# Expert weights: 19 lasting slots, refills in two halves, gather and scatter at other places

## What was changed

The once-used slots `BESIDE` and `SPREAD` go, so 20 slots hold the first 20 tiles; `AHEAD` holds tile 19; the 19 refilled slots are the same. Tiles 20 to 191 are all loaded in two transfers of 512 KB, rows of 4 KB in each partition, the first when TensorE has used half of the tile before in the slot and the second when it has used the rest; before, tiles 24 to 191 were loaded in one transfer with rows of 8 KB. The order of the two tiles of a pair of transfers is first halves, then second halves. `rope` is no longer stored and read back. On TensorE, half of the scatter stands between gate and up columns and half behind the up columns, in every pair, and the gather stands between the two groups of down columns. By the cyclic order of the slots, `KEPT` held tile 173 last; now it holds tile 190.

```diff
-AHEAD, BESIDE, SPREAD, KEPT = range(R + RX, R + RX + 4)
-FIRST_SLOTS = (R + 5, R + 3, R + 2, 0, 1, 2, 3, 4, 5, AHEAD, R, R + 1, 6, 7, 8, 9, 10, R + 4, 11, BESIDE, SPREAD, KEPT)
-ONCE = {3: SPREAD, 6: AHEAD, 7: BESIDE}
+AHEAD, KEPT = R + RX, R + RX + 1
+FIRST_SLOTS = (R + 5, R + 3, R + 2, 0, 1, 2, 3, 4, 5, AHEAD, R, R + 1, 6, 7, 8, 9, 10, R + 4, 11, KEPT)
+ONCE = {19: AHEAD}
 EARLY = len(FIRST_SLOTS)
+BY_HALVES = range(EARLY, 192)
...
-    return {3: 4, 7: 2, EARLY: 2, EARLY + 1: 2}.get(t - T_EXP, 1)
+    return 2 if t - T_EXP in BY_HALVES else 1
...
-    for h in range(2):
-        for ex in range(2):
-            t = T_EXP + EARLY + ex
-            if h:
-                slot_free(sp, g, t)
-            else:
-                sp.wait_ge(g.s["half_used"], 2)
-            sp.dma_start(g.ring[SLOT[t]][:, h * D:(h + 1) * D], w[t][:, h * D:(h + 1) * D]).then_inc(g.slot_filled[SLOT[t]], 16)
-    for t in range(T_EXP + EARLY + 2, T_LAYERS):
+        sp.dma_start(g.ring[SLOT[t]][:, :], w[t]).then_inc(g.slot_filled[SLOT[t]], 16)
+    for n in BY_HALVES[::2]:
+        for h in range(2):
+            for ex in range(2):
+                t = T_EXP + n + ex
+                if h:
+                    slot_free(sp, g, t)
+                else:
+                    sp.wait_ge(g.s["half_used"], 2 * ((BEFORE[t] - T_EXP) // 2 + 1))
+                part = slice(h * D, (h + 1) * D)
+                sp.dma_start(g.ring[SLOT[t]][:, part], w[t][:, part]).then_inc(g.slot_filled[SLOT[t]], 16)
+    for t in range(T_EXP + BY_HALVES[-1] + 1, T_LAYERS):
         slot_free(sp, g, t)
         sp.dma_start(g.ring[SLOT[t]][:, :], w[t]).then_inc(g.slot_filled[SLOT[t]], 16)
     n = max(t for t in range(T_EXP, T_LAYERS) if SLOT[t] == KEPT) - T_EXP
...
-            if m == 1 and tile == T_EXP:
+            if m == 1:
                 ins.then_inc(g.s["half_used"], 1)
...
             pe_columns(e, g, tile + 2 * half, b, 4, x(half), half == 0, half == 1)
+        if p:
+            pe_scatter(e, g, p - 1, 0)
         for half in range(2):
             pe_columns(e, g, tile + 4 + 2 * half, b + 1, 4, x(half), half == 0, half == 1)
         if p:
-            pe_scatter(e, g, p - 1, 0)
-            if not last:
-                pe_scatter(e, g, p - 1, 1)
+            pe_scatter(e, g, p - 1, 1)
...
-        if last:
-            pe_scatter(e, g, p - 1, 1)
...
+        e.wait_ge(s["a_copied"], p + 1)
+        pe_columns(e, g, tile + 8, b, EC, a, True, True)
         if p < CHUNKS - 1:
             e.wait_ge(s["pick_ready"], p + 2)
             pe_gather(e, g, 2 - b)
-        e.wait_ge(s["a_copied"], p + 1)
-        pe_columns(e, g, tile + 8, b, EC, a, True, True)
...
-    e.dma_start(g.dram["rope"], g.rope[:, :]).then_inc(s["rope_kept"], 16)
...
-    e.dma_start(g.rope[:, :], g.dram["rope"]).then_inc(s["rope_kept"], 16)
```

More of the change, by code:

```diff
@@ L194 @@
         "row_max row_exp prob mixed1 "
-        "mix_half o_half col_a col_b half_used x_kept rope_kept pick_ready pickw_ready gathered x_dve gy_act gy_dve "
+        "mix_half o_half col_a col_b half_used x_kept pick_ready pickw_ready gathered x_dve gy_act gy_dve "
         "silu_done act_ready act_turned a_copied put_turned put_ready last_scattered "
@@ L228, in __init__ @@
         self.s = {n: sem(n) for n in SEMS}
-        self.slot_filled = [sem(f"slot_filled_{i}") for i in range(R + RX + 4) if i != BESIDE]
-        self.slot_filled.insert(BESIDE, self.slot_filled[AHEAD])
+        self.slot_filled = [sem(f"slot_filled_{i}") for i in range(R + RX + 2)]
         self.bank_full = [sem(f"bank_full_{i}") for i in range(8)]
@@ L309, in filled @@
     def filled(self, e, t):
-        both = [o + T_EXP for o in ONCE if ONCE[o] in (AHEAD, BESIDE)]
-        e.wait_ge(self.slot_filled[SLOT[t]], 16 * (sum(map(pieces, both)) if t in both else USE[t] + pieces(t)))
+        e.wait_ge(self.slot_filled[SLOT[t]], 16 * (USE[t] + pieces(t)))
         return self.ring[SLOT[t]]
@@ L414, in memory @@
     g.ring += [g.area(f"ringx{n}", TILE) for n in range(RX - 1)] + [g.pool_a]
-    g.ring += [x_all[:, 2 * KC * P:4 * KC * P], (x_all[:, KC * P:2 * KC * P], g.gy[:, :]),
-               (g.act[:, :], g.a_s[:, :], g.rope[:, :], g.p("pool_w")), g.x_t]
+    g.ring += [x_all[:, 2 * KC * P:4 * KC * P], g.x_t]
     assert KC * P == D == TILE // 2
@@ L529, in slot_free @@
             sp.wait_ge(g.s["ada_placed"], 12)
[L530 to L534, removed]
         elif SLOT[t] == KEPT:
@@ L555, in sp_program @@
     for t in [*range(T_EXP), *(T_EXP + n for n in FIRST_TILES)]:
-        if SLOT[t] == BESIDE:
+        if SLOT[t] == KEPT:
             sp.wait_ge(g.s["h_scaled"], 2 * KC)
@@ L559, in sp_program @@
         slot_free(sp, g, t)
-        if pieces(t) == 1:
-            sp.dma_start(g.ring[SLOT[t]][:, :], w[t]).then_inc(g.slot_filled[SLOT[t]], 16)
-        else:
-            width = TILE // pieces(t)
-            for h in range(pieces(t)):
-                sp.dma_start(g.ring[SLOT[t]][h], w[t][:, h * width:(h + 1) * width]).then_inc(g.slot_filled[SLOT[t]], 16)
-    for h in range(2):
-        for ex in range(2):
-            t = T_EXP + EARLY + ex
-            if h:
-                slot_free(sp, g, t)
-            else:
-                sp.wait_ge(g.s["half_used"], 2)
-            sp.dma_start(g.ring[SLOT[t]][:, h * D:(h + 1) * D], w[t][:, h * D:(h + 1) * D]).then_inc(g.slot_filled[SLOT[t]], 16)
-    for t in range(T_EXP + EARLY + 2, T_LAYERS):
+        sp.dma_start(g.ring[SLOT[t]][:, :], w[t]).then_inc(g.slot_filled[SLOT[t]], 16)
[10 more added lines that the diff above has]
+    for t in range(T_EXP + BY_HALVES[-1] + 1, T_LAYERS):
         slot_free(sp, g, t)
@@ L958, in pe_columns @@
         for ex in range(2):
[L959 to L963, removed]
-            if m == 1 and tile == T_EXP:
+            ins = e.matmul(g.bank[bank][ex * SLOTS:(ex + 1) * SLOTS, :], stat(m, ex),
+                           pair[ex][:, m * 512:(m + 1) * 512], start=first and m == 0, stop=last and m == blocks - 1)
+            if m == 1:
                 ins.then_inc(g.s["half_used"], 1)
@@ L993, in pe_experts @@
         tile, b = T_EXP + 12 * p, 2 * (p % 2)
-        last = p == PAIRS - 1
         x = lambda half: lambda m, ex: g.x_s[:, 4 * half + m, ex * SLOTS:(ex + 1) * SLOTS]
@@ L2273, in dve_layer @@
     cos, sin = (g.rope[:, o:o + S].unsqueeze(1).to_broadcast([P, 2, S]) for o in (0, S))
-    e.wait_ge(s["rope_kept"], 32)
     for i in range(4):
@@ L2578, in pool_program @@
     e.wait_ge(s["bias_in"], 32)
-    e.wait_ge(s["rope_ready"], 2)
-    e.dma_start(g.dram["rope"], g.rope[:, :]).then_inc(s["rope_kept"], 16)
     g.full(e, "pol", 3)
@@ L2693 @@
     dram["x_kept"] = nc.dram_tensor("x_kept", (P, KC * S), F32, kind="Internal").ap()
-    dram["rope"] = nc.dram_tensor("rope_kept", (P, 2 * S), F32, kind="Internal").ap()
     out = nc.dram_tensor("out", (P, KC * S), F32, kind="ExternalOutput").ap()
```

## The program it belongs to

```python
N_EXPERTS = 32; EXPERT_TOPK = 2; D_EXPERT = 512
weights = pg_top * jax.nn.softmax(ze_top, axis=-1)
combine = jnp.einsum('nk,nke->ne', weights, one_hot(expert_id, N_EXPERTS))
y = jnp.zeros_like(hf)
for e in range(N_EXPERTS):
    act = jax.nn.silu(hf @ w_g[e]) * (hf @ w_u[e])
    y = y + combine[:, e:e + 1] * (act @ w_d[e])
...
x = x + gate2 * y_moe
```

## Baseline

| what | before |
|---|---|
| median of 3 runs | 1379.45 us (1378.8 to 1379.68) |
| the profiled execution: time / span in the trace | 1379.51 us / 1377.7 us |
| TensorE busy, share of span | 1329.3 us, 96% |
| mean granted clock, share of full speed | 0.995 |
| DMA over the span | 365.15 MB, 265 GB/s |
| experts' part of the chain that ended last | TensorE L962 15%, L975 2%, L947 1%; DMA ring 10%, ringx 4% |

### One profiled run, no edit

One profiled execution on the slowest core, in us unless ns is written; L12 is line 12 of the kernel. 1 busy time (PEld: TensorE's weight loads), 2 busy tenths in 40 slices (PEclk: granted clock), 3 DMA queues, 4 the chain that ended last, 5 costly groups with the idle time before them and its releaser, 6 DMA issues.

```text
span 1377.7 us, 21079 instructions
## 1 busy us (share of the span) xinstructions
PE 1329.3 (96%) x8758; PEld 1003.9 (73%) x8758; DVE 634.7 (46%) x1423; ACT 298.0 (22%) x595; POOL 9.0 (1%) x20
## 2 busy tenths in 40 slices
PE   8999999999999988888999999999999999999997
PEld 5888886453343334333588789999998878999996
DVE  2477465121001000010378847775455784777454
ACT  2234102112111111111243521220013352122000
POOL 0000000000000000000000000000000000000000
PEclk9999999999999999999999999999999999999999
DMA  9997787899999999999954144445444414454510
GB/s 392 363 414 269 302 355 258 330 421 420 421 421 421 421 421 421 421 421 421 420 224 154 62 153 153 172 165 173 164 155 153 153 62 153 154 183 156 182 62 32
DMA packets 52545, 365.15 MB, mean 265 GB/s; under 512 B 6225, under 2 KB 6529, under 8 KB 9441
## 3 DMA queue, kind: packets, MB, share of 16 engines
q1 hardware_dynamic: 49680, 355.49, 65.5%
q10 hardware_dynamic: 1888, 5.04, 1.3%
q0 software_dynamic: 880, 3.24, 0.6%
HBM read 359.28 MB, written 2.37 MB: 263 GB/s over the span
## 4 chain that ended last, share of the span: by engine, by line
PE 83%; DMA 14%; DVE 1%; ACT 1%; issue 0%; DVEq 0%; SPq 0%
PE bank L1224 26%; PE bank L647 20%; PE bank L962 15%; DMA ring<-in_weights 10%; PE bank L659 5%; DMA ringx<-in_weights 4%; PE bank L975 2%; PE bank L1369 2%; PE bank L1160 2%; PE bank L775 2%; PE bank L947 1%; PE bank L1273 1%; PE bank L1324 1%; PE bank L719 1%; PE bank L1350 1%; PE bank L1337 1%
## 5 line engine op out<-in xcount | busy, mean ns | idle before, releaser
L962 PE MATMUL bank<-ring,cst 128*64 128x512 f32 x632 | 174.6, 594 | 13.9 <-DMA ring<-in_weights 9.8
L647 PE MATMUL bank<-h,ring 128*128 128x256 f32 x832 | 184.1, 381 | 0.1
L647 PEld LDWEIGHTS bank<-h,ring 128*128 128x128 f32 x832 | 157.2, 190 | 22.4 <-issue 1.7
L962 PEld LDWEIGHTS bank<-ring,cst 128*64 128x64 f32 x632 | 55.8, 137 | 104.1 <-issue 104.1
L1224 PE MATMUL bank<-hid,ring 128*128 128x128 f32 x912 | 115.6, 276 | 0.0
L1224 PE MATMUL bank<-h,ring 128*128 128x128 f32 x896 | 113.8, 276 | 0.0
L2144 DVE TENSOR_TENSOR act<-act,bank 128x512 f32<-128x512 f32 x16 | 11.0, 688 | 220.8 <-PE bank L962 220.8
L1224 PEld LDWEIGHTS bank<-hid,ring 128*128 128x128 f32 x912 | 108.6, 192 | 0.0
L962 PE MATMUL bank<-ringx,cst 128*64 128x512 f32 x272 | 100.6, 594 | 7.0 <-DMA ring<-in_weights 5.7
L1224 PEld LDWEIGHTS bank<-h,ring 128*128 128x128 f32 x896 | 107.0, 192 | 0.1
L962 PE MATMUL bank<-ring,a_s 128*64 128x512 f32 x328 | 92.4, 596 | 3.2 <-ACT a_s L1529 3.2
(11 more groups left out here) (397 smaller groups left out, 1846.6 us busy)
## 6 DMA issues: line engine op xcount, KB each, us to landing
ring<-in_weights SPq DMA_DIRECT2D x264, 1024.0 KB, 12.1
ringx<-in_weights SPq DMA_DIRECT2D x49, 1024.0 KB, 26.0
pool_a<-in_weights SPq DMA_DIRECT2D x9, 1024.0 KB, 26.1
x<-in_weights SPq DMA_DIRECT2D x9, 1024.0 KB, 26.0
x<-in_x SPq DMA_DIRECT2D x1, 1024.0 KB, 5.1
pool_a<-in_cst ACTq DMA_DIRECT2D x1, 1024.0 KB, 6.3
bias<-bias_rows POOLq DMA_DIRECT2D x1, 1024.0 KB, 17.0
x_all<-in_weights SPq DMA_DIRECT2D x1, 1024.0 KB, 6.7
```

What stands on the lines that cost most here:

```text
L647: ins = e.matmul(u.ap[:, 0:S], w[:, k * width + j * P:k * width + (j + 1) * P], acts[:, k, :], start=k == 0, stop=k == kc - 1)
L962: ins = e.matmul(g.bank[bank][ex * SLOTS:(ex + 1) * SLOTS, :], stat(m, ex), block, start=first and m == 0, stop=last and m == blocks - 1)
```

## Forecast, written ahead of the run

The prediction took the transfers to bound the kernel where the change acts, DMA engines full at 420 GB/s. Its terms, -2.5 - 1.5 + 4 + 6 = +6 us, gave 1385.5 us, range 1376 to 1395.

## On the chip

Run time went up by 1.3%.

The changed kernel took 1398.07 us (median of 4 runs, 1395.93 to 1399.1) against 1379.57 us before (1378.8 to 1380.01). The ratio is 1.0133, with a 95% interval of 1.0119 to 1.0147: it is 18.5 us slower. The profiled execution has a span of 1397.2 us, against 1377.7 us before.

A forecast was written before the change was run, and what follows sets the result against it.

The forecast's parts named there:

- rows of 4 KB, a term of 6 us: Tile stream through the experts: halved rows flow slower, a loss of 1.5% over 172 tiles of 2.5 us, costing 6 us.
- one short stretch of halves at 399 GB/s: Only stretch before the change where such halves flow steadily: 399 GB/s against 420; called short and not purely of them.
- The handover behind the experts: Behind the last expert column: x's reload must wait for tile 190, so the addition to x comes about 4 us later.
- The gain at the start: Early experts: the stream no longer stands still from 252 to about 257.5 us; one more tile loaded, 2.5 us gained.
- The scatter in front of the up columns: In the experts, before the last up columns: the moved scatter falls into waits for weights, about 1.5 us gained net.
- Freeing half a slot earlier: Early experts: refills by halves, with no once-used slots among the first tiles, keep the stream running; part of 2.5 us gained.

## Afterwards

### Why the prediction was wrong

It was right that the kernel would be slower and where; it forecast 1385.5 us with a range up to 1395, and 1398.07 were measured. Both of its costs were too small and one of its two gains too large; the sum of its four terms (2.5 us gained at the start of the experts, 1.5 by the place of the scatter, 4 lost by the late reload of x, 6 by the shorter rows) was +6 us, and +18.5 were measured.

**The main cause: rows of 4 KB, a term of 6 us that measured 11.6 us by the rows alone and 14 us for the halved refills as a whole.** Through the experts the transfers set the pace: the DMA engines are full, and TensorE waits for weights in the second half of this stage. Halving the refills halved the rows of each partition from 8 KB to 4 KB, and the stream fell from 421 to 409 GB/s, by 2.9%, over more than 400 us. Loading tiles from 22 on whole again, all else as changed, gave 421 GB/s and 1384.02 us. Loading them in single transfers of 1 MB with rows of 4 KB gave 409 GB/s and 1395.59 us, so it is the row and not the count of transfers. The step that failed was the size: the prediction had one short stretch of halves at 399 GB/s against 420, called it impure, and took a loss of 1.5% in place of that stretch's 5%, with no row for the 1.5. The measured 2.9% lies between the two. The stretch was indeed a poor guide: in the changed kernel the same 2 us show 391 GB/s and the long stream 409. The sum by rows would have been 172 tiles x 2.49 us x 2.9% = 12.4 us.

The Trainium skill ("DMA: Bandwidth & Descriptors", "Why small descriptors are slow (HBM only)") puts a fixed cost of some 3 cycles on each packet, against one cycle for 32 bytes. An estimate from that page alone is 131 cycles for a row of 4 KB, 128 of them for data, and 259 for one of 8 KB, 256 of them for data, a loss of 1.2%: the right sign, but less than half of the 2.9% measured, and the measurement decides. By the measured rates the estimate is 9 ns for each additional packet: 8192 bytes at 421/16 GB/s per engine take 311.3 ns, two packets of 4096 bytes at 409/16 take 320.5 ns. The same page of the Trainium skill, under "Measured (HBM→SBUF, 128 partitions, SWDGE, issued from GpSimd)", gives about 10.5 ns per packet as the floor of a 4 KB transfer of 64 packets. That is a whole small packet on another path and not the price of one more packet in a full stream, so that the two are near does not show that they are the same cost.

**The handover behind the experts, a term of 4 us that measured 7.6 us in the trace.** The prediction saw that the slot on x now holds tile 190, so that x can be read back only behind the last expert column, and that the addition would come about 4 us later: it came 3.8 us later. It stopped there. The next layer's tiles wait in the same queue behind x (1.1 us more), and TensorE, idle for 4.67 us, came back with a granted clock of 0.50, so that its first tile took 10.12 us instead of 7.38 (2.7 us more). Moving only the last two tiles out of the slot on x, halves kept, brought 1390.27 us, 7.8 us less; on top of whole tiles the same move was worth 5.4 us (1384.02 to 1378.64). The part of the clock varies: with whole tiles TensorE was idle for 3.84 us and the first tile then took 9.82 us, and with whole tiles in rows of 4 KB it was idle for 3.71 us and the tile took 8.86.

**The gain at the start, 2.5 us, of which 0.4 us or less was left.** The stream did run through where it had stood still, and by 257 us it was 0.83 MB, 2.0 us, ahead. The prediction took a lead won early to be kept. But TensorE was then working from filled slots, and with fewer of them filled ahead the stream caught up with TensorE: from 290 to 300 us the sync engine waited for a slot and the rate dropped from 420 to 351 GB/s, which gave back 0.69 MB. These rows are from the run with whole tiles and the early reload of x. By 325 us it had moved 44.02 MB since 200 us against 43.84 before, 0.18 MB or 0.4 us of the stream, and its last up columns ended 0.3 us earlier.

**The scatter in front of the up columns, 1.5 us, measured 1.2 us: this term was right.** In every run with the new order the last down columns start 3.1 us behind the end of the last up columns, where before it took 4.31, since half of the scatter no longer stands between them. In the times it does not stand out: with whole tiles and the early reload of x, slots and order together give 1378.64 us against 1379.47, a ratio of 0.9995 with an interval of 0.9985 to 1.0005, where the prediction had 4.0 us for the two.

**Freeing half a slot earlier, a part of the gain at the start, showed no worth.** With rows of 4 KB in both, refills by halves took 1398.07 us and whole refills 1395.59. In the middle of the experts a transfer of 1 MB landed 26.7 us after its issue before the change, where one from rest took 5.1 us: most of this is waiting for its turn. That an earlier issue only waits longer is argued from this and was not tried by itself.

### What to carry to other kernels

When a stage is bound by one long stream of transfers, a change that refines its grain is priced on the whole stream: here 12 GB/s of 421 for rows of 4 KB in place of 8 KB cost some 12 us, and nothing that finer refills could save in the first 20 us of the stage came near. If half a slot is to be refilled early, the tile could be laid out in memory so that the row stays long, or only those tiles halved whose issue is not already queued; neither was tried here.

When the number of slots or their first filling changes, look up which tile each shared area holds last: here a reload behind the last use delayed its reader by 3.8 us, the weights queued behind it by 1.1 us more, and the first tile of an engine that had gone idle by the 2.7 us of its lower clock.

### What the runs showed of the hardware that was not expected

- Rows of 4 KB against 8 KB, both long, both with the DMA engines full (share 1.03 and 1.01): 409 against 421 GB/s, and 409 both for transfers of 512 KB and of 1 MB. The share of busy time does not show the loss; the GB/s do.
- The time from issue to landing in the full queue was 26.7 us for 1 MB in rows of 8 KB, 18.5 us for 1 MB in rows of 4 KB and 15.3 us for 512 KB in rows of 4 KB. At the measured rates that is 11.2, 7.6 and 6.3 MB under way, so fewer bytes were under way with short rows. That is not what lowers the rate: early in the experts before the change, rows of 8 KB landed after 8.8 to 12.9 us and flowed at 419 GB/s.
- In a gap of 4.67 us without matmuls the granted clock fell to 0.50 and stayed there for some 6 us of work. After gaps of 3.84 and 3.71 us in two other runs it was at 0.50 too, for a part of the first tile.
